# Four layer norms of a two-block transformer: another order of their sums, shifts and weight casts

### What is the reference?

```python
def layer_norm(x, g, b):
    mu = jnp.mean(xf, -1, keepdims=True)
    var = jnp.mean(jnp.square(xf - mu), -1, keepdims=True)
    return ((xf - mu) * lax.rsqrt(var + LN_EPS) * g + b)
...
x = first_block(x)                                   # ends with x + 0.5 * swiglu(rms_norm(x))
x = layer_norm(x, ln_in_g, ln_in_b)                  # ln_in
x = layer_norm(ALPHA * x + mixer_0(x), ...)          # ln1_0
x = layer_norm(ALPHA * x + swiglu(x), ...)           # ln2_0
x = layer_norm(ALPHA * x + mixer_1(x), ...)          # ln1_1
x = layer_norm(ALPHA * x + moe(x), ...)              # per token row, not touched here
```

### Which lines change?

Four norms keep their mathematics and get another order.

- The mean used for an early shift comes from four chunks instead of six and is multiplied ahead of the first half of the last item, not ahead of the second half. VectorE applies it to chunks in pairs (`norm_last`).
- Chunk 6 is added to `xT` when the first half of the last item is done, chunk 7 at the end. VectorE sums chunks 4 to 6 and two of the squares; TensorE takes five products instead of eight at the end (`norm_end`), and three more products that leave chunk 7, centred, in PSUM bank 7.
- Of the eight subtractions of the remaining mean, four come ahead of the root's result, three between the scalings behind it, and chunk 7 needs none (`norm`).
- The cast of the second item's weights is split in two halves, done by ScalarE behind the fourth and sixth chunk (`second_cast`), and the low parts come from VectorE in halves; the first half of the second item waits for its half alone.
- The first item behind the norm starts on `xh` of a chunk and takes the `xl` product last (`halves_product`).
- GpSimd adds the bias to `xT` once all eight `xl` are out (`norm_bias`).

Left out below: the counters' tables, the removal of the casts from their former places, the calls, and in `columns` and `mixed_columns` the same early `norm_middle` and the signal behind the first half that `norm_last` waits for.

```diff
             def norm_sums(name, n):
 
                 i = LN[name]
-                for c in range(6):
-                    pool.wait_ge(evac_done, n - 2 + c // 2)
-                    if c == 0:
-                        ins = nc.gpsimd.tensor_copy(part_sum[:], xT[:, 0])
-                    else:
-                        pool.wait_ge(n_sum, LN_SUMS * i + c)
-                        ins = nc.gpsimd.tensor_tensor(part_sum[:], part_sum[:], xT[:, c], ALU.add)
-                    ins.then_inc(n_sum, 1)
-                for c in range(4):
-                    pool.wait_ge(n_sq, LN_SQUARES * i + c + 1)
-                    if c == 0:
-                        ins = nc.gpsimd.tensor_copy(part_square, squares_of[0])
-                    else:
-                        pool.wait_ge(n_sum, LN_SUMS * i + 6 + c)
-                        ins = nc.gpsimd.tensor_tensor(part_square, part_square, squares_of[c], ALU.add)
-                    ins.then_inc(n_sum, 1)
+                pool.wait_ge(evac_done, n - 2)
+                nc.gpsimd.tensor_tensor(part_sum[:], xT[:, 0], xT[:, 1], ALU.add).then_inc(n_sum, 1)
+                pool.wait_ge(evac_done, n - 1)
+                for c in (2, 3):
+                    pool.wait_ge(n_sum, LN_SUMS * i + c - 1)
+                    nc.gpsimd.tensor_tensor(part_sum[:], part_sum[:], xT[:, c], ALU.add).then_inc(n_sum, 1)
+                pool.wait_ge(n_sq, LN_SQUARES * i + 1)
+                nc.gpsimd.tensor_tensor(part_square, square_pairs[0][:, 0], square_pairs[0][:, 1], ALU.add).then_inc(n_sum, 1)
+                for c in (2, 3, 4):
+                    pool.wait_ge(n_sq, LN_SQUARES * i + c // 2 + 1)
+                    pool.wait_ge(n_sum, LN_SUMS * i + c + 2)
+                    nc.gpsimd.tensor_tensor(part_square, part_square, square_pairs[c // 2][:, c % 2], ALU.add).then_inc(n_sum, 1)
 
             def norm_bias(name):
 
+                pool.wait_ge(x_lo, split_base[name] + KD)
                 for c in range(KD):
-                    pool.wait_ge(x_lo, split_base[name] + c + 1)
                     nc.gpsimd.tensor_scalar(xT[:, c], xT[:, c], vec(LN_AFFINE[name][1])[:, c:c + 1], None, ALU.add).then_inc(n_bias, 1)
...
-                    if c < 6:
-                        act.wait_ge(n_ctr, 2 * KD * i + c + 1)
-                    else:
-                        act.wait_ge(evac_done, n + 1)
-                    nc.scalar.activation(squares_of[c], xT[:, c], ACT.Square).then_inc(n_sq, 1)
-                act.wait_ge(n_mean, 2 * i + 2)
+                for pair in range(3):
+                    act.wait_ge(n_ctr, vec_step(i, "shift", pair))
+                    nc.scalar.activation(flat(square_pairs[pair]), flat(xT[:, 2 * pair:2 * pair + 2]), ACT.Square).then_inc(n_sq, 1)
+                act.wait_ge(n_ctr, vec_step(i, "six"))
+                nc.scalar.activation(square_six, xT[:, 6], ACT.Square).then_inc(n_sq, 1)
+                act.wait_ge(evac_done, n + 1)
+                nc.scalar.activation(square_seven, xT[:, 7], ACT.Square).then_inc(n_sq, 1)
+                act.wait_ge(n_mean, pe_step(i, "rest"))
                 nc.scalar.activation(mean_square, ps[:, 3], ACT.Square, scale=float(KD) ** 0.5).then_inc(n_sq, 1)
                 act.wait_ge(n_stat, i + 1)
...
+            def second_cast(n, h):
+
+                act.wait_ge(raw_loaded[n % 2], (n // 2 + 1) * 16)
+                act.wait_ge(item_done, n - 1)
+                cols = slice(h * (ITEM // 2), (h + 1) * (ITEM // 2))
+                ins = nc.scalar.copy(wh[:, n % 2, cols], raw[:, n % 2, cols])
+                if h:
+                    ins.then_inc(hi_ready, 1)
+
+            def norm_hi(name, n):
                 i, b = LN[name], vec(LN_AFFINE[name][1])
                 for k in range(KD):
                     act.wait_ge(n_out, KD * i + k + 1)
                     if name in split_base:
                         nc.scalar.activation(xh[:, k], xT[:, k], ACT.Identity, bias=b[:, k:k + 1]).then_inc(x_hi, 1)
+                        if k in (3, 5):
+                            second_cast(n + 2, (k - 3) // 2)
                     else:
                         nc.scalar.activation(xT[:, k], xT[:, k], ACT.Identity, bias=b[:, k:k + 1]).then_inc(n_bias, 1)
...
-            def norm_shift(name, old):
-
-                i = LN[name]
-                dve.wait_ge(n_mean, 2 * i + 1)
-                for c in range(KD):
-                    by = -float(KD) / 6.0 / (1.0 if c < 6 else old)
-                    nc.vector.scalar_tensor_tensor(xT[:, c], ps[:, 2], by, xT[:, c], ALU.mult, ALU.add).then_inc(n_ctr, 1)
-                dve.wait_ge(n_ctr, 2 * KD * i + KD)
+            def norm_last(name, n, bank, old, new):
+
+                i, x6, x7 = LN[name], xT[:, 6], xT[:, 7]
+                dve.wait_ge(n_mean, pe_step(i, "mean"))
+                for pair in range(4):
+                    if pair == 2:
+                        dve.wait_ge(evac_done, n)
+                    by = -float(KD) / 4.0 / (old if pair == 3 else 1.0)
+                    x2 = xT[:, 2 * pair:2 * pair + 2]
+                    nc.vector.scalar_tensor_tensor(x2, ps[:, 2].unsqueeze(1).to_broadcast([P, 2, S]), by, x2, ALU.mult,
+                                                   ALU.add).then_inc(n_ctr, 1)
+                dve.wait_ge(n_mean, pe_step(i, "half"))
+                dve.wait_ge(n_ctr, vec_step(i, "shift", 3))
+                add_chunks(x6, ps[:, bank], old, new).then_inc(n_ctr, 1)
+                if n + 1 < len(sizes):
+                    dve_split(n + 1, (n + 1) % 2, (n + 1) // 2, sizes[n + 1])
+                nc.vector.tensor_tensor(part_sum[:], xT[:, 4], xT[:, 5], ALU.add).then_inc(n_ctr, 1)
+                dve.wait_ge(n_ctr, vec_step(i, "rest"))
+                nc.vector.tensor_tensor(part_sum[:], part_sum[:], x6, ALU.add).then_inc(n_ctr, 1)
+                dve.wait_ge(item_done, n + 1)
+                add_chunks(x7, ps[:, bank + 1], old, new).then_inc(evac_done, 1)
+                five = square_pairs[2][:, 1]
+                dve.wait_ge(n_sq, LN_SQUARES * i + 4)
+                nc.vector.tensor_tensor(five, five, square_six, ALU.add).then_inc(n_ctr, 1)
+                dve.wait_ge(n_ctr, vec_step(i, "squares"))
+                dve.wait_ge(n_sq, LN_SQUARES * i + 5)
+                nc.vector.tensor_tensor(five, five, square_seven, ALU.add).then_inc(n_ctr, 1)
...
             def norm(name, n):
                 i, (g, b) = LN[name], LN_AFFINE[name]
-                dve.wait_ge(evac_done, n + 1)
-                dve.wait_ge(n_mean, 2 * i + 2)
+                split = name in split_base
+
+                def centre(k):
+                    nc.vector.tensor_tensor(xT[:, k], xT[:, k], ps[:, 3], ALU.subtract).then_inc(n_ctr, 1)
+
+                def out(k):
+                    if k < KD - 1:
+                        dve.wait_ge(n_ctr, vec_step(i, "centre", k))
+                        src = xT[:, k]
+                    else:
+                        dve.wait_ge(n_mean, pe_step(i, "seven"))
+                        src = ps[:, 7]
+                    nc.vector.scalar_tensor_tensor(xT[:, k], src, vec(g)[:, k:k + 1], rstd[:], ALU.mult, ALU.mult).then_inc(n_out, 1)
+
+                def low(k):
+                    if split:
+                        dve.wait_ge(x_hi, split_base[name] + k + 1)
+                        nc.vector.scalar_tensor_tensor(xl[:, k], xT[:, k], vec(b)[:, k:k + 1], xh[:, k].bitcast(F32), ALU.add,
+                                                       ALU.subtract).then_inc(x_lo, 1)
+
+                dve.wait_ge(n_mean, pe_step(i, "rest"))
                 dve.wait_ge(n_sq, LN_SQUARES * (i + 1))
-                for k in range(KD):
-                    nc.vector.tensor_tensor(xT[:, k], xT[:, k], ps[:, 3], ALU.subtract).then_inc(n_ctr, 1)
-                dve.wait_ge(n_ctr, 2 * KD * (i + 1))
+                for k in range(4):
+                    centre(k)
                 dve.wait_ge(n_rstd, i + 1)
-
-                def low(k):
-                    dve.wait_ge(x_hi, split_base[name] + k + 1)
-                    nc.vector.scalar_tensor_tensor(xl[:, k], xT[:, k], vec(b)[:, k:k + 1], xh[:, k].bitcast(F32), ALU.add,
-                                                   ALU.subtract).then_inc(x_lo, 1)
-
-                split = name in split_base
-                for k in range(KD):
-                    nc.vector.scalar_tensor_tensor(xT[:, k], xT[:, k], vec(g)[:, k:k + 1], rstd[:], ALU.mult,
-                                                   ALU.mult).then_inc(n_out, 1)
-                    if split and k >= 1:
-                        low(k - 1)
+                out(0)
+                for k in range(1, KD):
+                    out(k)
+                    low(k - 1)
+                    if 2 <= k < 5:
+                        centre(k + 2)
+                low(KD - 1)
                 if split:
-                    low(KD - 1)
+                    m = n + 2
+                    for h in range(2):
```

(115 more changed lines are left out.)

13 lines of the change are left out of this document (6 added, 7 removed).

### What did one profiled run look like?

The page is one execution under the profiler, slowest core; times in us unless marked ns, Lnnn a source line. Parts: engine busy times, 40 slices in busy tenths (PEclk is TensorE's granted clock), DMA queues, the critical chain, the costliest instruction groups (busy, mean ns, idle before and its releaser), DMA issues.

```text
span 2584.7 us, 37991 instructions
## 1 busy us (share of the span) xinstructions
PE 2492.5 (96%) x15206; PEld 2012.9 (78%) x15206; DVE 1394.4 (54%) x2070; ACT 1006.2 (39%) x1382; POOL 211.6 (8%) x173
## 2 busy tenths in 40 slices
PE   8999999998999999999999999999998999999998
PEld 6888888876788887877768888877665888888885
DVE  5433446575543344566463323366655667666766
ACT  4222233345322222346342212233553555555552
POOL 1000010010100002200130000220002000000010
PEclk9999999999999999999999999999998999999999
DMA  4222223211222232320112322223114777777783
GB/s 154 105 106 82 107 85 118 69 39 49 102 104 103 82 110 69 110 98 34 66 66 97 114 82 105 90 79 113 50 44 157 264 272 286 269 269 271 277 309 135
DMA packets 52615, 332.13 MB, mean 128 GB/s; under 512 B 6689, under 2 KB 6817, under 8 KB 21025
## 3 DMA queue, kind: packets, MB, share of 16 engines
q1 hardware_dynamic: 45184, 310.60, 33.4%
q0 software_dynamic: 5888, 17.55, 2.1%
q10 hardware_dynamic: 1440, 2.57, 0.3%
HBM read 317.19 MB, written 12.98 MB: 128 GB/s over the span
## 4 chain that ended last, share of the span: by engine, by line
PE 86%; DVE 7%; ACT 4%; issue 2%; DMA 1%; POOL 0%; ACTq 0%; DVEq 0%; POOLq 0%
PE ps L2429 17%; PE ps L2430 17%; PE ps L2431 17%; PE ps L920 5%; PE ps L1554 3%; PE ps L1538 3%; PE ps L1556 3%; PE ps L1555 3%; PE ps L419 2%; PE ps L1593 2%; PE ps L1594 1%; PE ps L1595 1%; PE ps L1580 1%; PE ps L975 1%; PE ps L1010 1%
## 5 line engine op out<-in xcount | busy, mean ns | idle before, releaser
L2429 PE MATMUL ps<-xh,wh 128*128 128x512 f32 x1280 | 503.6, 393 | 28.9 <-DVE xl L2282 14.0
L2430 PE MATMUL ps<-xl,wh 128*128 128x512 f32 x1280 | 501.1, 391 | 0.0
L2431 PE MATMUL ps<-xh,wl 128*128 128x512 f32 x1280 | 501.0, 391 | 0.0
L2001 DVE TENSOR_TENSOR wl<-raw,wh 128x2048 fp32r<-128x2048 f32 (+3 forms) x137 | 330.5, 2413 | 155.2 <-ACT wh L1996 155.2
L1996 ACT CAST wh<-raw 128x2048 fp32r<-128x2048 f32 (+3 forms) x137 | 270.6, 1975 | 343.5 <-PE ps L2431 306.0
L1823 DVE TENSOR_TENSOR wml<-raw_m,wmh 128x2048 fp32r<-128x2048 f32 (+1 forms) x144 | 301.8, 2111 | 153.9 <-ACT wmh L1671 153.6
L1671 ACT CAST wmh<-raw_m 128x2048 fp32r<-128x2048 f32 (+1 forms) x144 | 255.0, 1772 | 204.5 <-PE ps L1538 118.0
L2429 PEld LDWEIGHTS ps<-xh,wh 128*128 128x128 f32 x1280 | 242.2, 189 | 85.7 <-issue 19.3
L2431 PEld LDWEIGHTS ps<-xh,wl 128*128 128x128 f32 x1280 | 242.1, 189 | 51.0
L2430 PEld LDWEIGHTS ps<-xl,wh 128*128 128x128 f32 x1280 | 242.3, 189 | 50.3 <-issue 0.5
L2429 PE MATMUL ps<-ah,wh 128*128 128x512 f32 x528 | 206.2, 391 | 0.0
(11 more groups left out here) (397 smaller groups left out, 4038.4 us busy)
## 6 DMA issues: line engine op xcount, KB each, us to landing
raw_m<-in_moe SPq DMA_DIRECT2D x104, 1024.0 KB, 5.9
raw<-in_ffn_up SPq DMA_DIRECT2D x65, 1024.0 KB, 4.8
raw_m<-in_moe SPq DMA_DIRECT2D x32, 768.0 KB, 4.5
raw<-in_in SPq DMA_DIRECT2D x20, 1024.0 KB, 4.9
raw<-in_ffn_down SPq DMA_DIRECT2D x12, 1536.0 KB, 6.5
raw<-in_ffn_down SPq DMA_DIRECT2D x12, 1280.0 KB, 5.5
raw<-in_cmp SPq DMA_DIRECT2D x8, 1024.0 KB, 4.8
raw<-in_out SPq DMA_DIRECT2D x8, 1024.0 KB, 4.8
```

The lines of the kernel that those rows point to most:

```text
L2001: nc.vector.tensor_tensor(wl[:, slot, 0:size], raw[:, slot, 0:size], wh[:, slot, 0:size].bitcast(F32), ALU.subtract).then_inc(lo_ready, 1)
L2429: nc.tensor.matmul(dst, hi_w, hi_x, start=(k == 0), stop=False)
L2430: nc.tensor.matmul(dst, hi_w, lo_x, start=False, stop=False)
L2431: return nc.tensor.matmul(dst, lo_w, hi_x, start=False, stop=(k == last_k))
```

### How fast was the old version?

| what | us |
|---|---|
| median of three runs (lowest to highest) | 2584.09 (2583.35 to 2584.43) |
| span of the profiled execution | 2584.7 |
| TensorE busy / weight loads | 2492.5 (96%) / 2012.9 |
| VectorE, ScalarE, GpSimd busy | 1394.4, 1006.2, 211.6 |
| share of the chain of waits: TensorE, VectorE, ScalarE, issue | 86%, 7%, 4%, 2% |
| end of the last weight product ahead of the four norms | 1017.79, 1305.44, 1680.55, 1967.02 |
| first weight product behind the first three norms | 1029.34, 1316.99, 1692.09 |
| mean granted clock, as a share of full speed | 0.988 |

### What happened to the run time?

The kernel now needs 0.66% less time.

The changed kernel took 2565.92 us (median of four runs, 2565.6 to 2567.7), beside 2584.26 us (2583.35 to 2584.81) for the kernel before in the same comparison: a ratio of 0.9934 (0.9922 to 0.9946), or 18.3 us less. The forecast of 2568.5 us was 2.6 us too high, and its range holds the time.

The account below looks back on a forecast made before the run. The prediction took the way between TensorE's last weight product and the next stage's first as the bound, with VectorE then setting the pace. Savings at four norms sum to 17 us, less 1.5, giving 2568.5 us, between 2563 and 2576.

Parts of the forecast that it names:

- The first product 7.3 us after the last weight product: Behind a norm, single steps of sums, root, scaling and cast put TensorE's first product at +7.3 us instead of +11.5.
- The four subtractions ahead of the root: At each norm, the subtractions that stood ahead of the scaling were to hide behind the sums and the root.
- VectorE sets the pace: Behind the first product, VectorE's 16 steps and 3 subtractions take 12.5 us; last `xl` about +18.4, first item ends near +19.7.
- the forecast by norm: Savings of 5.2 us at `ln_in`, 6.0 at `ln1_0`, 4.7 at `ln2_0` and about 1.4 at `ln1_1`; sum 17 us.
- three late subtractions: Behind the root, three subtractions count among VectorE's steps at 0.66 us each; at `ln1_1` they reduce the gain.
- The casts in halves let the second item follow at once: Behind the first item, halved weight casts let the second item start at once; part of 5.2, 4.7 and 6.0 us.
- The 1.5 us taken off for a lowered clock and semaphore delays: From the 17 us sum, 1.5 us is deducted for a lowered clock in the first item and semaphore delays.
- The 1.10 us scalings at `ln1_0`: At `ln1_0`, scalings that coincide with GpSimd's bias additions were to fall back from 1.10 to 0.66 us.
- The forecast's way to a slower kernel: GpSimd slows 19 VectorE steps by 0.44 us, costing 8.4 us at each of three norms, ending at 2592; slower: 0.02.

### Why was the prediction right?

**The main cause is the shorter way from the last weight product to the first product behind a norm, on which TensorE has work meanwhile.** At `ln2_0` that way fell from 11.5 to 7.5 us, and TensorE's idle time in it from 4.68 to 0.41 us. With the new order of sums, shifts and subtractions alone the kernel took 2572.67 us against 2582.91, 10.2 us less, where the whole change saved 18.3 us (17.0 by later runs of the kernel before). The second cause is the hand-out: weights of the second item cast early and in halves, the first item started on the high part of each chunk, and GpSimd's bias additions held back until VectorE is done. That alone took 2578.14 us against 2582.96, 4.8 us less; by the trace about half of it lies at `ln1_0`, where the scalings fell from 1.10 to 0.66 us from start to start.

**The first product 7.3 us after the last weight product: held at two norms, 1.1 us short at `ln1_0`.** It was built from the durations of single steps: addition 0.8, sums, two root steps of about 0.6, scaling 0.76, cast 0.73. It came at +7.5 behind `ln_in` and `ln2_0` and at +8.4 behind `ln1_0`, where the norm's first sum was 0.84 us late, because VectorE's additions ahead of it were slow beside GpSimd's (the last section shows them). The four subtractions ahead of the root, 2.48 us, did hide behind the sums and the root: VectorE waited another 0.69 us for the root.

**From there VectorE sets the pace, with its last `xl` at +18.4 and the first item's end at +19.7: held, half a microsecond short, and over one at `ln1_0`.** At `ln2_0` they came at +18.7 and +20.2, at `ln1_0` at +19.7 and +21.0, and the forecast by norm (5.2, 6.0, 4.7 and 1.4 us) stood against 5.07, 5.59, 4.46 and 1.69. The forecast counted three late subtractions into that pace, and it was right that they cost: with seven chunks centred ahead of the root the kernel took 2562.95 us, though its first product came 1.0 us later. By the traces that order is worth 2.4 us.

What the forecast did not say is that VectorE's earlier end is the smaller part of the gain at the first item. The last steps of VectorE there, before and after, at `ln2_0`:

```profile
1699.15 1.63 DVE L2282 SCALAR_TENSOR_TENSOR xl<-xT,vecs,xh 128x512 fp32r<-128x512 f32 x2
```

```profile
1689.51 1.63 DVE L2324 SCALAR_TENSOR_TENSOR xl<-xT,vecs,xh 128x512 fp32r<-128x512 f32 x2
```

The last `xl` moved from +20.2 to +18.7, 1.5 us, but the item's end from +24.4 to +20.2. The other 2.7 us come from TensorE, which started earlier and at full speed and ended 1.4 us behind that `xl` instead of 4.0.

**The casts in halves let the second item follow at once: held.** It starts with no gap. With the cast in one piece the second item waited 2.01 us behind each of three norms, and the kernel took 2574.86 us. In the kernel before the whole cast cost less because the first item itself ended late; a shorter tail uncovers it.

**The 1.5 us taken off for a lowered clock and semaphore delays: the term that failed.** The forecast expected the clock to fall in the first item. It fell in the kernel before (0.58 of 2.4 GHz in the first 4 us of the item behind `ln2_0`, behind 4.68 us without work), and not in the changed one (1.00, behind 0.41 us). The terms by norm add up to 17.3 us and the traces show 16.8, so at most 0.5 was to be taken off. The deduction is the larger part of the 2.6 us by which the forecast was too high.

What the recovered clock is worth is only bounded. In the kernel before, with its gap filled at two norms by products that nobody reads, the clock stayed at full speed there and the first item ended 2.1 and 1.5 us earlier, but the late whole cast left 0.6 and 0.7 us of it (2580.52 us against 2582.96, an interval that ends at no difference). With the hand-out alone, where the casts are early and the clock fell, TensorE ended 3.1 to 3.3 us behind the last `xl`, in the whole change 1.4. So, as an estimate from these rows, up to 1.9 us at each of three norms of what the shorter tail adds to the early casts can be the clock's; no run kept the clock up without the shorter tail and with the early casts.

**The 1.10 us scalings at `ln1_0` blamed on GpSimd's bias additions: held for the old order, not for the new one.** In the changed kernel, where these additions come behind the last `xl`, the scalings are back at 0.66 us from start to start. They are so too in the old order of sums and subtractions once the hand-out, which holds GpSimd back, is put in alone. In the kernel before they took longer at `ln1_0` alone, and not at `ln_in` and `ln2_0`, where GpSimd starts only behind the last `xl`. But with GpSimd's additions moved back beside them in the new order they stayed at 0.66, and the first item ended only about 0.35 us later (the kernel took 2566.14 us, as without this edit). So by these runs GpSimd slowed them in one sequence of steps and not in another; what makes the difference stays open. The forecast's way to a slower kernel, 19 steps of VectorE slowed by GpSimd at each norm, was closed by the change itself, and with GpSimd back beside them two of these steps at `ln1_0` were longer, 1.09 and 0.95 us.

Two more things stay open: 1.5 us between the times (18.3) and the norms' share in the traces (16.8), most of which goes when the kernel before is taken from its 21 later runs (17.0); and why the one profiled execution of the kernel before ran its loop over the experts 5.8 us slower than all others.

### What carries over to other kernels?

At a norm between two product stages, write down the way from the last product to the first as a chain of single steps; a forecast from such durations was good to half a microsecond per norm here. Shorten the tail and hand out the next weights early together: filling the gap alone left the second item waiting 0.9 us, a short tail with a late cast left it waiting 1 to 2 us. Work that the pacing engine could do while it waits for the root belongs ahead of the root, even if the first product then comes a little later: three subtractions moved there saved 2 to 3 us.

### What did the runs show of the hardware that was not expected?

GpSimd slowed VectorE in a place that the forecast did not have. VectorE's additions of two SBUF chunks, 0.69 us elsewhere, took 1.78 and 1.66 us in the changed kernel at `ln1_0`, while GpSimd added squares. VectorE, GpSimd and TensorE there:

```profile
1299.53 1.78 DVE L2293 TENSOR_TENSOR ssum<-xT 128x512 f32<-128x512 f32 x1
1301.34 1.66 DVE L2295 TENSOR_TENSOR ssum<-ssum,xT 128x512 f32<-128x512 f32 x1
...
1303.52 0.68 DVE L2300 TENSOR_TENSOR scaled<-scaled 128x512 f32<-128x512 f32 x1
```

```profile
1296.15 4.60 POOL L2071 TENSOR_TENSOR gated<-gated,sq 128x512 f32<-128x512 f32 x2
1300.90 1.55 POOL L2071 TENSOR_TENSOR gated<-gated,scaled 128x512 f32<-128x512 f32 x1
```

```profile
1303.05 1.12 PE L2506 MATMUL ps<-ssum,consts 128*128 128x512 f32 x2 [0.84 <-DVE ssum L2295]
```

TensorE waited 0.84 us for the late sum, a new wait that the forecast had not seen. At `ln_in` and `ln2_0` GpSimd ended its additions during the first of the two, which took 1.77 and 1.78 us, and the second took 0.69. The Trainium skill, GPSIMD Engine Reference, section 1, says that GpSimd shares its SBUF interfaces with VectorE and contends with instructions that have two SBUF inputs. These additions agree, and so do five scalings of the kernel before at `ln1_0` (1.10 to 1.18 us beside GpSimd's bias additions, 0.73 to 0.76 without); but in the changed order, beside the same bias additions, all eight scalings kept 0.74 to 0.75 us, and of the eight `xl` steps, which also read two SBUF chunks, two were slowed (1.09 and 0.95 us).

Gaps of 3.89 and 4.68 us without work ahead of the first item were followed by half speed (1.2 GHz) in every case here, gaps of 0.41 to 1.43 us in none. A gap of 2.01 us ahead of the second item was followed by it at `ln1_0` (a granted clock of 0.50 from 1329 to 1332) and not at `ln_in` and `ln2_0` (1.00), in one and the same execution.
